# Neighbourhood bias on TensorE: from a streamed table behind a full identity to bias rows as weights with a 64-row identity streamed

## Chip, cores, metric

The kernel runs on the 8 cores of one Trainium2 chip, one program with data of its own on each. The metric is device microseconds of the slowest core, from one launch. The matrix unit is called PE or TensorE, its weight loads PEld; DVE is VectorE, ACT ScalarE, POOL GpSimd, SP SyncE.

## The reference

Four layers; in each, three attention branches (A, B, C) share one input projection, and their results are merged, projected and followed by an MLP. Only branch C has the bias in question. For its latent tokens, a grid of 16 rows by 64 columns, it is

```
s_lat = einsum('brqhd,brkhd->bhrqk', qg, kg) * scale + bias
s_ctx = einsum('brqhd,bkhd->bhrqk', qg, k_ctx) * scale
p = softmax(concat([s_lat, s_ctx]))
o = p_lat @ vg + p_ctx @ v_ctx
```

with 8 heads of 64 features, a window of 8 rows by 16 columns of keys, and a bias per head that depends on the difference of rows and of columns only (-30000 stands for "outside the window" in the kernel's table).

## The kernel before

A core holds 1,024 tokens, with features on the partitions. The attention of a layer is one stream of 216 steps (`STEPS`, 80 of A, 80 of B, 56 of C), put together by `attention_steps`, and written out engine by engine; no scheduler moves anything. A step is a tile of two heads, one on partitions 0 to 63 and one on 64 to 127, by 512 columns of scores a head. `pe_scores` (L676 on) writes them keys on partitions, queries on columns, into two PSUM banks, `2 * (i % 2) + x` for head x; ScalarE takes the exponential of both banks in one instruction (L1012, L1015) into `pring`; `pe_values` (L748) follows three steps later with matmuls of 65 columns in C (64 values and the sum). Step i may write its banks once the exponential of step i - 2 has read them (the wait on `EXP`). Between the steps `pe_fill` puts pieces of other work by the fixed plan `fill_plan`: quarters of projections (L802, L813), the modulation of the next layer (L594, 16 matmuls of one column), and transposes of finished units (L792).

C has 8 units a layer (four pairs of heads j, two halves of the queries qp), each 7 steps: two with context keys and five with latent keys, which get the bias. A latent step has two parts of 256 queries each (one key tile each). That makes 40 steps with a bias a layer, 160 in all. The first three units of a layer still have projection pieces (L802) between the steps, the other five, here called the tail, only transposes and some modulation.

The bias table of a layer is loaded by GpSimd in four pieces of 448 KB (`pool_bias`) into the free tile `nf`: for each head, 14 blocks of 64 columns, one a difference of grid rows, with a key's place on the partitions. `pe_scores` opens a step's bank with one matmul per head, weights the 128 x 128 identity `identb`, moving operand the table with a stepped view of 2 x 256 columns (L702), and the scores (L707) accumulate on top. Scores have 64 contracted rows, so the two heads' matmuls use the lower and the upper half of the array's rows; the bias matmuls use all 128.

Weights come through the ring `wring` by transfers of 768 or 1,024 KB that GpSimd issues (L1481) when TensorE has freed a slot. TensorE's own instructions come from memory too, over queue q8.

Of the kernel before, what the change touches and what calls it, by code (L numbers as in the profile page):

```python
# [17 lines left out]
DEPTH = 4  # L18
# [354 lines left out]
def build(known):  # L373
    nc = bass.Bass("TRN2", target_bir_lowering=False)
    es = ExitStack()
    with es:
        def din(name, shape):
            return nc.dram_tensor(name, list(shape), F32, kind="ExternalInput").ap()
# [14 lines left out]
        rbx_d = din("rbx", [DEPTH, 128, 8 * 896])  # L393
# [11 lines left out]
        def sb(name, shape, dt):  # L405
            return es.enter_context(nc.sbuf_tensor(name, list(shape), dt))
# [9 lines left out]
        identb = sb("identb", [128, 128], BF16)  # L416
# [21 lines left out]
        ps = es.enter_context(nc.psum_tensor("psall", [128, 8, 512], F32))  # L438
# [53 lines left out]
        def QT(mix, j, c0, c1):  # L492
            o = (QBOFF if mix == "B" else QOFF) + j * 1024
            return arena[:, o + c0: o + c1]

        def KT(mix, j, c0, c1):
            o = KBOFF if mix == "B" else KOFF + j * 1280
            return arena[:, o + c0: o + c1]
# [30 lines left out]
        def part_view(t, dims):  # L529
            return bass.AP(t.tensor, t.offset, [list(t.ap[0])] + [list(d) for d in dims])  # L530

        def ECt(h, c0, c1):
            o = h % 4 * 896
            return nf[:, :, :].rearrange("p a b -> p (a b)").bitcast(BF16)[:, o + c0: o + c1]

        def OT(c, c0, c1):
# [134 lines left out]
        def pe_scores(pe, l, i):  # L671

            st = STEPS[i]
            mix = st.mix
            if i >= 2:
                pe.wait_ge(EXP.sem, EXP.at(l, i - 2))  # L676
            else:
                for n in HEAD[-4 + 2 * i:][:2]:
                    (wait_act_read if n[0] == "V" else wait_dve_read)(pe, (n[0], l) + n[1:])
            if mix == "A" and st.qp == 0 and st.parts[0][0] == 4:  # L680
                pe.wait_ge(KRA.sem, KRA.at("P", l, "A", "k", st.j, 1))
            if st.first:
                if mix == "A":
                    pe.wait_ge(FIN.sem, FIN.at("P", l, "A", "q", st.j, st.qp))
                elif mix == "B":
                    pe.wait_ge(FIN.sem, FIN.at("P", l, "B", "q", st.j, st.qp))
                    pe.wait_ge(KRD.sem, KRD.at("P", l, "B", "k", 0, 1))
                else:
                    pe.wait_ge(EVD.sem, EVD.at("P", l, "C", "q", st.j, st.qp))
                    pe.wait_ge(KRD.sem, KRD.at("P", l, "C", "k", st.j, 1))  # L690
                if st.g == 0:
                    pe.wait_ge(s_ck[MIXES.index(mix)], 16 * (l + 1))
            cbias = mix == "C" and st.parts[0][0] < 8
            if cbias:
                if st.qp == 0 and STEPS[i - 1].parts[0][0] == 9:
                    pe.wait_ge(s_rb[st.j % 2], 16 * (2 * l + st.j // 2 + 1))
                k1, q0, _, _ = st.parts[0]
                u0 = (6 - 2 * k1 + 8 * st.qp) * 64 + q0
                for x in range(2):
                    t = ECt(2 * st.j + x, u0, u0 + 128)  # L700
                    b = bass.AP(t.tensor, t.offset, [list(t.ap[0]), [128, 2], [1, 256]])
                    pe.matmul(ps[:, 2 * (i % 2) + x, :], identb[:, :], b, start=True, stop=False)  # L702
            for kt, q0, n, o in st.parts:
                stop = not cbias or o + n == 512
                for x in range(2):
                    p = slice(64 * x, 64 * x + 64)
                    mm = pe.matmul(ps[:, 2 * (i % 2) + x, o:o + n],  # L707
                                   KT(mix, st.j, kt * 128, (kt + 1) * 128)[p, :],
                                   QT(mix, st.j, st.qp * 512 + q0, st.qp * 512 + q0 + n)[p, :], start=not cbias,
                                   stop=stop)  # L710
            mm.then_inc(SCD.sem, SCD.done((l, i)))
# [105 lines left out]
        def pe_stream(pe, l):  # L817
            for n in range(NS):
                pe_scores(pe, l, n)
                for f in FILLS[l][n]:  # L820
                    pe_fill(pe, l, f)
                if VALUES[n]:
                    pe_values(pe, l, VALUES[n])
# [683 lines left out]
        def pool_bias(pool, l, j):  # L1507

            if j >= 2:
                pool.wait_ge(SCD.sem, SCD.at(l, NA + NB + 14 * (j - 1) - 1))  # L1510
            else:
                pool.wait_ge(HTD.sem, HTD.at(l, 0, 7, 1))
            pool.dma_start(out=ECt(2 * j, 0, 1792), in_=rbx_d[l, :, j * 1792:(j + 1) * 1792]).then_inc(
                s_rb[j % 2], 16)

        def gpsimd_program(pool):
            for i, (b, _) in enumerate(WBLK):
                if b[0] == "mod" and i and WBLK[i - 1][0][0] == "kv":
                    pool.wait_ge(FIN.sem, FIN.at("v", WBLK[i - 1][0][1], "A", V_LATE[-1]))
                pool_weights(pool, b)  # L1520
                l = b[1]
                if b == ("q", 0, "A"):
                    pool.dma_start(out=permb[:, :], in_=perm_d[:, :]).then_inc(s_perm, 16)
                    pool.dma_start(out=identb[:, :], in_=ident_d[:, :]).then_inc(s_ident, 16)
                if b[0] == "kv":
                    pool.wait_ge(MMD.sem, MMD.at("V", l, "A", 2))
                    pool_context(pool, l, "A")
                if b == ("q", l, "B"):
                    pool_context(pool, l, "B")
                if b == ("q", l, "C"):  # L1530
                    pool_context(pool, l, "C")
                    pool_bias(pool, l, 0)
                    pool_bias(pool, l, 1)
                if b == ("g", DEPTH - 1, 0, 0) or b[0] == "mod" and l and b[2] == 0:
                    pool_bias(pool, l if b[0] == "g" else l - 1, 2)
                if b == ("g", l, 0, 1 if l == DEPTH - 1 else 0):
                    pool_bias(pool, l, 3)
# [113 lines left out]
def _rbx_table(rel_bias):  # L1651
    p = np.arange(128)
    ck = p % 64
    half = p // 64
    u = np.arange(14)
    cq = np.arange(64)
    dr = 13 - u[None, :] + half[:, None]
    dr_ok = (dr >= 0) & (dr <= 14)
    drc = np.clip(dr, 0, 14)
    dc = np.clip(ck[:, None] - cq[None, :] + 15, 0, 30)  # L1660
    c0 = np.clip(cq - 8, 0, 48)
    win = (ck[:, None] >= c0[None, :]) & (ck[:, None] < c0[None, :] + 16)
    g = rel_bias[:, :, drc[:, :, None], dc[:, None, :]]
    ok = dr_ok[:, :, None] & win[:, None, :]
    g = np.where(ok[None, None], g, np.float32(NEGM)).astype(np.float32)
    g = np.transpose(g, (0, 2, 1, 3, 4)).reshape(DEPTH, 128, 8 * 896)
    return np.ascontiguousarray(g)


def _prep(inputs):  # L1670
# [5 lines left out]
    perm = _perm()  # L1676
    lqb = np.ascontiguousarray(np.broadcast_to(I["lambda_qk"].reshape(1, 1024), (128, 1024)))
    rbx_s = _rbx_table(I["rel_bias"])
    rbx_p = np.zeros_like(rbx_s)
    fm_s = _fm_table(True)  # L1680
# [112 lines left out]
```

## Time and profile before

| | us |
|---|---|
| median of 3 runs (lowest, highest) | 2944.93 (2941.69, 2945.61) |
| profiled execution, its own time | 2945.96 |
| its span, slowest core (3) | 2944.9 |
| spans of the 8 cores | 2935.2 to 2944.9 |
| TensorE busy, share of the span | 2800.1 (95%) |
| ScalarE busy, share of the span | 1546.8 (53%) |

A matmul's duration in the profile is modelled and overlaps its successor's; what one costs in a row of them is read from the chain in order of time, whose pieces don't overlap. "issue" is time in which an engine waited for nothing that the profile shows. Stretches are in microseconds from the start of the span. A row of a stretch gives its bounds, its length, the busy time of PE, PEld, DVE, ACT and POOL (with the number of their instructions), TensorE's granted clock, the mean busy share of the 16 DMA engines and GB/s. A row of a group by line gives line, engine, operation, tiles, the rows by columns of the array that it uses, its shape and count, then busy us and mean ns of one, then idle time ahead of it and what ended it. A row of a DMA queue gives packets, MB and the share of the 16 engines' time.

### The profile page before, as it was taken

How to read it: one execution, taken by the hardware profiler on the slowest of the kernel's cores; microseconds unless marked ns; L12 is line 12 of the kernel's file. 1: busy time of each engine (PE TensorE's matmuls, PEld its weight loads, DVE VectorE, ACT ScalarE, POOL GpSimd, SP SyncE). 2: the span in 40 equal slices, each digit the busy share in tenths (PEclk: the TensorE clock that was granted, in tenths of full speed). 3: DMA queues.
4: the chain of work that ended last, by engine and by line, in shares of the span. 5: the costliest groups of instructions: out<-in, count | busy, mean ns of one | idle time of the engine just before them, and what ended most of it. 6: DMA issues, size and time to landing. Idle time of an engine off the chain costs nothing.

```text
span 2944.9 us, 57701 instructions; the slowest of 8 cores (2935.2 to 2944.9 us)
## 1 busy us (share of the span) xinstructions
PE 2800.1 (95%) x21024; PEld 1370.1 (47%) x21024; DVE 1328.6 (45%) x2263; ACT 1546.8 (53%) x1971; POOL 146.3 (5%) x282
## 2 busy tenths in 40 slices
PE   1899999999999999999999999999999999999998
PEld 0455544444455544444445554444444555444443
DVE  0675444531276444443146635444216654545322
ACT  2698852431279974253048897234206888624311
POOL 0000000000010000000000000000001000000000
PEclk9999999999999999999999999999999999999999
DMA  9365254354465453433446525444334751243442
GB/s 192 94 118 108 50 101 79 72 83 75 68 137 95 96 93 69 89 70 73 78 94 132 91 68 107 74 77 80 72 72 105 126 102 51 51 79 72 82 76 72
DMA packets 80748, 259.09 MB, mean 88 GB/s; under 512 B 21600, under 2 KB 30944, under 8 KB 61536
## 3 DMA queue, kind: packets, MB, share of 16 engines
q0 software_dynamic: 50912, 207.18, 41.5%
q1 hardware_dynamic: 29568, 48.23, 4.6%
q8 instruction: 182, 2.98, 0.4%
q14 instruction: 86, 0.70, 0.1%
HBM read 420.59 MB, written 41.94 MB: 157 GB/s over the span
## 4 chain that ended last, share of the span: by engine, by line
PE 86%; DVE 5%; ACT 3%; issue 3%; SPq 1%; DMA 1%; DVEq 0%; ACTq 0%
PE psall L899 15%; PE psall L886 14%; PE psall L832 11%; PE psall L748 9%; PE psall L707 8%; PE psall L802 6%; PE psall L842 6%; PE psall L870 4%; PE psall L642 3%; PE psall L813 2%; PE psall L702 2%; SPq L1545 1%; PE psall L594 1%; PE psall L792 1%; DMA xT_s<-xT 1%
## 5 line engine op out<-in xcount | busy, mean ns | idle before, releaser
L1015 ACT ACTIVATE pring<-psall,sm_s 128x1024 bf16<-128x1024 f32 x480 | 524.2, 1118 | 91.6 <-PE psall L707 84.4
L886 PE MATMUL psall<-hT_s,wring 128*128 128x512 bf16 x2048 | 454.9, 384 | 14.3 <-ACT hT_s L951 14.0
L899 PE MATMUL psall<-arena,wring 128*128 128x512 bf16 x2048 | 452.5, 379 | 0.0
L1012 ACT ACTIVATE pring<-psall 128x1024 bf16<-128x1024 f32 x384 | 390.4, 1024 | 54.2 <-PE psall L707 49.3
L748 PE MATMUL psall<-arena,pring 128*128 128x65 bf16 (+1 forms) x6912 | 408.8, 204 | 7.9 <-issue 3.2
L748 PEld LDWEIGHTS psall<-arena,pring 128*128 128x128 bf16 x6912 | 347.2, 98 | 147.1 <-issue 55.2
L832 PE MATMUL psall<-hT_s,wring 128*128 128x512 bf16 x1536 | 362.8, 379 | 0.0
L934 ACT ACTIVATE sqb<-xT_s 128x512 bf16<-128x512 f32 x144 | 89.7, 626 | 498.0 <-DVE xT_s L1404 443.7
L707 PE MATMUL psall<-arena 64*128 64x256 bf16 (+1 forms) x2560 | 339.9, 314 | 11.2 <-ACT pring L1012 6.2
L886 PEld LDWEIGHTS psall<-hT_s,wring 128*128 128x128 bf16 x2048 | 202.2, 99 | 265.1 <-issue 31.1
L1071 ACT ACTIVATE rf<-psall,sm_s 128x512 f32<-128x512 f32 x192 | 131.9, 687 | 356.8 <-PE psall L832 356.7
L899 PEld LDWEIGHTS psall<-arena,wring 128*128 128x128 bf16 x2048 | 200.4, 98 | 241.6
L1417 DVE TENSOR_TENSOR arena<-rf 128x512 bf16<-128x512 f32 x256 | 176.5, 692 | 276.3 <-ACT rf L1089 276.3
L1089 ACT ACTIVATE rf<-psall 128x512 f32<-128x512 f32 x256 | 151.7, 595 | 261.6 <-PE psall L886 257.9
L1404 DVE SCALAR_TENSOR_TENSOR xT_s<-psall,mT,xT_s 128x512 f32<-128x512 f32 x128 | 95.7, 750 | 415.4 <-PE psall L899 368.6
L802 PE MATMUL psall<-hT_s,wring 128*128 128x512 bf16 x832 | 252.3, 385 | 4.4 <-DVE arena L1336 3.7
L832 PEld LDWEIGHTS psall<-hT_s,wring 128*128 128x128 bf16 x1536 | 149.5, 98 | 178.5
L842 PE MATMUL psall<-arena,wring 128*128 128x512 bf16 x768 | 197.0, 379 | 0.0
L707 PEld LDWEIGHTS psall<-arena 64*128 64x128 bf16 x2560 | 93.3, 93 | 164.7 <-issue 118.4
L1388 DVE TENSOR_TENSOR raw<-psall,rf 128x512 f32<-128x512 f32 x128 | 88.5, 692 | 150.9 <-PE psall L842 145.5
L642 PE MATMUL psall<-hT_s,wring 128*128 128x512 bf16 x512 | 120.2, 383 | 10.3 <-ACT hT_s L951 9.5
L951 ACT ACTIVATE hT_s<-nf,mT,modA 128x512 bf16<-128x512 f32 x128 | 97.0, 804 | 48.9 <-DVE nf L1185 48.5
(108 smaller groups left out, 2360.5 us busy)
## 6 DMA issues: line engine op xcount, KB each, us to landing
wring<-w_ff POOLq DMA_DIRECT2D x64, 1024.0 KB, 9.0
wring<-w_mod POOLq DMA_DIRECT2D x48, 1024.0 KB, 13.6
wring<-w_gb POOLq DMA_DIRECT2D x48, 768.0 KB, 7.8
wring<-w_qkv POOLq DMA_DIRECT2D x28, 1024.0 KB, 9.4
nv<-stage SPq DMA_DIRECT2D x72, 256.0 KB, 2.3
nkT<-stage SPq DMA_DIRECT2D x72, 256.0 KB, 2.4
wring<-w_o POOLq DMA_DIRECT2D x8, 1024.0 KB, 9.3
nf<-rbx POOLq DMA_DIRECT2D x16, 448.0 KB, 13.0
```

The lines of the kernel that those rows point to most:

```text
L642: mm = pe.matmul(bank(name), wv[:, k, j * 128:(j + 1) * 128], hT[:, k, h * 512:(h + 1) * 512], start=k == 0, stop=k == 7)
L707: mm = pe.matmul(ps[:, 2 * (i % 2) + x, o:o + n], KT(mix, st.j, kt * 128, (kt + 1) * 128)[p, :], QT(mix, st.j, st.qp * 512 + q0, st.qp * 5 ...
L748: mm = pe.matmul(value_sums(mix, x, c), pring[:, i % NP, x, e:e + 128], V_and_one(mix, kt, st.j, x), start=st.first and opens, stop=st.las ...
L802: mm = pe.matmul(out, wv[:, k, j * 128:(j + 1) * 128], hT[:, k, h * 512:(h + 1) * 512], start=k == 0, stop=k == 7)
L832: i = pe.matmul(bank(("G", l, c, h, br)), gv[:, k, c % 2 * 128:(c % 2 + 1) * 128], hT[:, k, h * 512:(h + 1) * 512], start=k == 0, stop=k == 7)
L842: i = pe.matmul(bank(("B", l, c, h, br)), bv[:, k, c % 2 * 128:(c % 2 + 1) * 128], OT(br * 4 + k, h * 512, (h + 1) * 512), start=k == 0, s ...
L886: mm = pe.matmul(bank(("F", l, j, h)), wv[:, k, j % 4 * 128:(j % 4 + 1) * 128], hT[:, k, h * 512:(h + 1) * 512], start=k == 0, stop=k == 7)
L899: mm = pe.matmul(bank(("E", l, c, h)), wv[:, j, :], arena[:, j * 1024 + h * 512:j * 1024 + (h + 1) * 512], start=j == 0, stop=j == 31)
L1012: act.activation(out=pring[:, i % NP, :, :], in_=ps[:, 2 * (i % 2):2 * (i % 2) + 2, :], func=AF.Exp, scale=0.125).then_inc(EXP.sem, EXP.do ...
L1015: act.activation(out=pring[:, i % NP, :, :], in_=ps[:, 2 * (i % 2):2 * (i % 2) + 2, :], func=AF.Exp, bias=smc("mb", st.col), scale=0.125). ...
L1089: act.activation(out=rf[:, n % 4, :], in_=bank(("F", l, j, h)), func=AF.Relu).then_inc(EVA.sem, EVA.done(("F", l, j, h)))
L1417: dve.tensor_tensor(out=arena[:, j * 1024 + h * 512:j * 1024 + (h + 1) * 512], in0=rf[:, n % 4, :], in1=rf[:, n % 4, :], op=ALU.mult).then ...
```

## The change

The table is transposed on the host: a query's column (0 to 63) now lies on the partitions, head 0 of a pair on partitions 0 to 63 and head 1 on 64 to 127, and the free axis holds 14 blocks of 128 keys. A block of 64 partitions by 128 keys is now the weights, and a 64 x 64 block of the identity on the same partitions is streamed: the product puts the bias, keys on partitions, into 64 columns of the bank. A step takes 8 such matmuls a head (two key tiles by four rows of queries), the two heads in turn, where it took one. The bytes of the table, its load and its wait stay.

```diff
-                k1, q0, _, _ = st.parts[0]
-                u0 = (6 - 2 * k1 + 8 * st.qp) * 64 + q0
-                for x in range(2):
-                    t = ECt(2 * st.j + x, u0, u0 + 128)
-                    b = bass.AP(t.tensor, t.offset, [list(t.ap[0]), [128, 2], [1, 256]])
-                    pe.matmul(ps[:, 2 * (i % 2) + x, :], identb[:, :], b, start=True, stop=False)
+                for kt, q0, _, o in st.parts:
+                    for r in range(4):
+                        u = 6 - 2 * kt + 8 * st.qp + q0 // 64 + r
+                        for x in range(2):
+                            p = slice(64 * x, 64 * x + 64)
+                            pe.matmul(ps[:, 2 * (i % 2) + x, o + r * 64:o + r * 64 + 64],
+                                      bias_table(st.j, u * 128, u * 128 + 128)[p, :], identb[p, p],
+                                      start=o == 0 and r == 0, stop=False)
...
-            pool.dma_start(out=ECt(2 * j, 0, 1792), in_=rbx_d[l, :, j * 1792:(j + 1) * 1792]).then_inc(
+            pool.dma_start(out=bias_table(j, 0, 1792), in_=rbx_d[l, :, j * 1792:(j + 1) * 1792]).then_inc(
...
-    g = np.transpose(g, (0, 2, 1, 3, 4)).reshape(DEPTH, 128, 8 * 896)
+    g = np.transpose(g.reshape(DEPTH, 4, 2, 128, 14, 64), (0, 2, 5, 1, 4, 3)).reshape(DEPTH, 128, 8 * 896)
```

TensorE's order in a quiet unit of the first layer, before: values (L748), bias (L702), scores (L707), a quarter of a projection (L802).

```order
L748 MATMUL psall<-arena,pring 128x65 x8
L702 MATMUL psall<-nf,identb 128x512 x2
L707 MATMUL psall<-arena 128x256 x4
L802 MATMUL psall<-hT_s,wring 128x512 x2
L702 MATMUL psall<-nf,identb 128x512 x2
```

The same place after the change (lines below the edit are two higher: scores L709, projection L804, values L750).

```order
L750 MATMUL psall<-arena,pring 128x65 x8
L702 MATMUL psall<-identb,nf 128x64 x16
L709 MATMUL psall<-arena 128x256 x4
L804 MATMUL psall<-hT_s,wring 128x512 x2
L702 MATMUL psall<-identb,nf 128x64 x16
```

Nothing has changed places; two rows of 512 columns have become sixteen of 64, each with its weight load, and the bias now stands on the scores' side of the turn from 128 rows to halves.

TensorE's order in the tail of the first layer, before, where a bias follows scores with nothing between.

```order
L702 MATMUL psall<-nf,identb 128x512 x2
L707 MATMUL psall<-arena 128x256 x4
L702 MATMUL psall<-nf,identb 128x512 x2
L707 MATMUL psall<-arena 128x256 x4
L748 MATMUL psall<-arena,pring 128x65 x16
```

The same place after the change.

```order
L702 MATMUL psall<-identb,nf 128x64 x16
L709 MATMUL psall<-arena 128x256 x4
L702 MATMUL psall<-identb,nf 128x64 x16
L709 MATMUL psall<-arena 128x256 x4
L750 MATMUL psall<-arena,pring 128x65 x16
```

Before, the two rows in the middle go from halves to 128 rows and back; after, four rows in a row have the same shape. Such a place comes 16 times in the program, four a layer.

## Rows read from the trace of the kernel before

**Rows 1.** The page: busy time by engine, and the chain that ended last.
```profile
PE 2800.1 (95%) x21024; PEld 1370.1 (47%) x21024; DVE 1328.6 (45%) x2263; ACT 1546.8 (53%) x1971; POOL 146.3 (5%) x282
...
PE 86%; DVE 5%; ACT 3%; issue 3%; SPq 1%; DMA 1%; DVEq 0%; ACTq 0%
```

**Rows 2.** Busy time by engine in stretches of core 3, columns as explained above.
```profile
335.90:354.00 18.10, 18.10 (x196) 8.24 (x192) 9.98 (x18) 13.07 (x13) 0.32 (x1) 1.00 0.05 17
366.80:410.00 43.20, 40.30 (x595) 20.89 (x596) 21.58 (x42) 33.29 (x33) 3.17 (x6) 1.00 0.84 140
...
1792.60:1834.50 41.90, 39.81 (x591) 20.38 (x588) 21.85 (x42) 33.74 (x33) 3.17 (x6) 1.00 0.75 139
2506.00:2546.00 40.00, 36.66 (x464) 17.27 (x461) 21.34 (x37) 33.54 (x33) 1.59 (x3) 1.00 0.28 53
1094.30:1105.60 11.30, 10.08 (x158) 5.25 (x156) 6.72 (x13) 8.64 (x9) 0.53 (x1) 1.00 0.99 161
```

**Rows 3.** Groups by line and form, whole span.
```profile
L707 PE MATMUL psall<-arena 64*128 64x512 bf16 x896 | 176.9, 389 | 11.2 <-ACT pring L1012 6.2 <-ACT pring L1015 2.2 <-issue 1.3
...
L702 PE MATMUL psall<-nf,identb 128*128 128x512 bf16 x320 | 94.9, 377 | 7.4 <-ACT pring L1012 5.0 <-ACT pring L1015 2.5
...
L707 PEld LDWEIGHTS psall<-arena 64*128 64x128 bf16 x2560 | 93.3, 93 | 164.7 <-issue 118.4
```

**Rows 4.** Chain in order of time, quiet unit: start us, us, what.
```profile
347.50 0.25 PE psall L748 x8
347.75 0.43 PE psall L702 x2
```

**Rows 5.** Chain in order of time, tail, a modulation piece.
```profile
372.72 0.38 PE psall L594 x16
```

**Rows 6.** Timeline of weight loads, 339.2 to 339.5: start, us, engine, what.
```profile
339.25 0.11 PEld L707 LDWEIGHTS psall<-arena 64*128 64x128 bf16 x4 [0.42 <-issue]
```

**Rows 7.** Chain in order of time, tail of the first layer.
```profile
395.22 1.08 issue
...
397.02 0.33 PE psall L707 x4
397.35 0.54 PE psall L702 x2
```

**Rows 8.** Chain in order of time, tail, released by ScalarE.
```profile
385.39 0.59 PE psall L702 x2
```

**Rows 9.** The page: DMA queue of the instructions: packets, MB, share of 16 engines.
```profile
q8 instruction: 182, 2.98, 0.4%
```

**Rows 10.** DMA queues in 366.8 to 410.
```profile
q0 software_dynamic: 1016, 5.76, 82.0%
...
q8 instruction: 5, 0.08, 0.7%
```

**Rows 11.** Chain in order of time, tail of the second layer.
```profile
1095.72 0.85 issue
```

**Rows 12.** q8 in 393.8:393.95, 399.9:400.05, 1094.3:1094.4, 1100.2:1100.3, 1105.5:1105.6 (five).
```profile
q8 instruction: 1, 0.02, 38.3%
...
q8 instruction: 1, 0.02, 54.4%
...
q8 instruction: 1, 0.02, 56.9%
...
q8 instruction: 1, 0.02, 57.6%
...
q8 instruction: 1, 0.02, 57.2%
```

**Rows 13.** Timeline of POOL, 384 to 404: issues of weight transfers.
```profile
384.76 0.53 POOL L1481 DMA_DIRECT2D wring<-w_gb  x1 [7.88 <-PE psall L594]
393.43 0.53 POOL L1481 DMA_DIRECT2D wring<-w_gb  x1 [8.14 <-PE psall L594]
```

More of the change, by code:

```diff
@@ L530, in part_view, with bias_table @@
             return bass.AP(t.tensor, t.offset, [list(t.ap[0])] + [list(d) for d in dims])
-        def ECt(h, c0, c1):
-            o = h % 4 * 896
+        def bias_table(j, c0, c1):
+            o = j % 2 * 1792
             return nf[:, :, :].rearrange("p a b -> p (a b)").bitcast(BF16)[:, o + c0: o + c1]
```

## The prediction

> **What bounds the kernel now.** I read the page first: TensorE is busy 95% of the span, and the chain that ended last runs 86% through it, 5% through VectorE and 3% through ScalarE [rows 1]. So what TensorE sheds, the kernel mostly sheds, if nothing else takes its place. Then the stretches of branch C, one per layer. In its first part (335.9 to 354) TensorE never idles, and ScalarE, which takes the exponentials, is busy 13.07 of 18.10 us [rows 2]. In its tail (366.8 to 410), where few projection pieces stand between the steps, TensorE is busy 40.30 of 43.20 us and ScalarE 33.29 [rows 2]. Next the groups by line and form, for what one matmul costs where it follows others, and last the chain in order of time, piece by piece, because a modelled duration of 377 ns (L702, [rows 3]) overlaps its successor and is no cost.
>
> **What the bias costs now.** It is 320 matmuls of 512 columns, two a step, 160 steps [rows 3]. In the chain the two take 0.43 us wherever TensorE is the limit, 216 ns each: head after head [rows 4]. The two heads' scores do otherwise. 896 matmuls of 64 rows by 512 columns are busy 176.9 us, 395 ns for a pair where one alone lasts 389 [rows 3]. A pair that used the rows of the array in halves thus costs one matmul.
>
> **What the new form costs.** Sixteen matmuls a step, each with a weight load of its own, streaming 64 columns. Nearest rows: the values' matmuls, 65 columns and a 128-column load each, take 0.25 us for 8, 31 ns each [rows 4]; the modulation's, one column and a 128-column load each, take 0.38 us for 16, 24 ns each [rows 5]. If the heads run side by side, 8 pairs take 0.25 us. If they don't, 16 take 16 x 24 to 16 x 31 ns, 0.38 to 0.50 us, about what is there now. I take side by side: the scores' four loads are busy only 0.11 us together, with 93 ns for one [rows 3, 6], so the loads of the two halves overlap as well, and not only their streams. The trace has no small matmul in halves that follows another closely, which is why the second case keeps a chance of one in four, with its variants. Side by side saves 0.43 - 0.25 = 0.18 us a step, 160 x 0.18 = 28.8 us.
>
> **The turn of the array's shape.** Going between 128 rows and halves costs time: a bias that stands right behind scores takes 0.54 in the chain, not 0.43, so 0.11 a turn [rows 7]. In an ordinary step the turn is only moved, from bias-to-scores to values-to-bias. In the 16 places (4 a layer) where the bias stands right behind scores, both turns go: 16 x 0.22 = 3.5 us. Together 32.3 us. Where ScalarE's exponential releases the bias (L702 then 0.59 in the chain, [rows 8]), the bias is in the loop too, so the saving isn't lost there; and ScalarE's 33.29 us are below the 37 us that the tail would shrink to.
>
> **The table and its load.** The same bytes into the same tile, transposed on the host; the wait for it stays in the same place. Nothing.
>
> **What the change adds that has no line: instructions.** 2,560 matmuls for 320, so 2 x 2,240 = 4,480 more instructions on TensorE, with their loads. They come over queue q8, 182 packets of 2.98 MB [rows 9]: 16 KB each, and 21,024 matmuls over 182 are 115.5 matmuls a packet, with loads and waits. In the tail 5 packets came in 43.2 us [rows 10]. After it needs (595 + 25 x 14) / 115.5, about 8. In the same stretch the weights' queue q0 keeps the 16 DMA engines 82% busy [rows 10]. Does this bite already? Yes: the chain has 1.08 us of "issue" at 395.22, in the tail, and 0.85 at 1095.72 [rows 7, 11]. In both places a packet of q8 started at 393.8 to 393.95 and at 1094.3 to 1094.4 [rows 12], and the work resumed where the pieces end, at 396.30 and 1096.57, some 2.4 us behind it. TensorE had run out of instructions because the packet started late. In the quiet first part, DMA share 0.05 [rows 2], nothing of that kind is seen.
>
> How fast can packets come while the engines are full? Behind the two stops the next ones started 6.1 us (393.8 to 399.9), 5.9 us and 5.3 us later (1094.3, 1100.2, 1105.5) [rows 12], the DMA share over 1094.3 to 1105.6 being 0.99 [rows 2]. I take their mean, 5.8. The tail without any stop would shrink from 42.5 us (the mean of the first and the third layer's, 43.2 and 41.9, [rows 2]; there are three such) by 25 x 0.18 + 4 x 0.22 = 5.4 to 37.1 us, which asks for a packet every 4.6 us. With a DMA share of 0.79 (between 0.84 and 0.75, [rows 2]) I price a packet at 0.79 x 5.8 + 0.21 x 4.6 = 5.55 us; 8 make 44.4 us, 7.3 more than 37.1. Three layers: 22 us. The last layer's tail has a DMA share of 0.28 [rows 2], the other units of C are quiet or have projections between the steps; I charge nothing there.
>
> The Trainium skill speaks against this charge. "Runtime: NRT & Kernel Launch", section "Instruction fetch mechanics", says that instructions are refilled in blocks of 16 KiB over a DMA queue of the sequencer's own, and that the cost of crossing a block is mostly hidden. By that rule the charge would be 0 and the time that of the first rival below. The two stops of this trace disagree, and the block size agrees with 16 KB a packet.
>
> **Sum.** The profiled execution took 2945.96 us (span 2944.9), 1.0 above the median of 2944.93. 2945.96 - 32.3 + 22 = 2935.7: **2936 us**. The ends of the unknown terms: a stop price of 0 gives 2914. Its upper end is one packet for each of the weights' transfers, which in the tail are issued 8.7 us apart [rows 13]: 8 x 8.7 = 69.6 us for a tail instead of 42.5, three times 27.1, less the 5.4 of the last tail and 15 x 0.18 x 4 = 10.8 of the first three units: 3011. No row shows starts that far apart with instructions running out, so this end stands for little.
>
> **Rivals.**
> 1. Packets are hidden after all (they are asked for early enough, or get in between the weights' packets): 2914 to 2926. For it: only 5 packets in 43 us, one stop a tail. Against: the need nearly doubles. Chance 0.16.
> 2. The heads don't run side by side in this form, 0.38 to 0.50 us a step: -8 to +11 us, less 3.5 for the turns, and the tails then last 42.5 - 0.9 and -1.3 to +1.8 us, 40.3 to 43.4, against the packets' 44.4, so 1 to 4 us of stops in each of three. Together 2937 to 2966, middle 2950. For it: every row of closely following small matmuls is in full rows. Against: the overlap of loads in [rows 6]. Chance 0.20.
> 3. Slower, side by side, by packets alone: the mechanism is a packet that queues behind a whole weight transfer. It decides when eight packets in a tail take more than 37.1 + 32.3 / 3 = 47.9 us, 6.0 us each, only a little over my 5.55 and within the spacings seen. From there 2946 to 3011, most of it under 2970. For it: 5.9 and 6.1 are among three spacings. Against: while TensorE stands, weights are not asked for either, and the engines get free. Chance 0.20.
> 4. Weight loads cost by their columns and do not hide: PEld's 93 ns for one [rows 3], 16 in a row 1.49 us against 0.43, so +1.06 x 160 = +170 us, 3115. Against: 16 loads of 128 columns with their matmuls took 0.38 us in [rows 5]. Chance 0.02. The Trainium skill has this rule in "TensorE: Matmul & The Clock Gate", section "LDWEIGHTS (loading the stationary operand)": P / 1.2 ns for P columns, 107 ns here. By that figure it would be an estimated 1.7 us a step; the row of 24 ns for load and matmul disagrees for loads that follow each other.
>
> **Numbers.** My forecast, side by side and about two thirds of it eaten by instruction supply, 2926 to 2946: chance 0.42. About 0.2%, 5.9 us, is what a measurement tells from no change. Faster holds the forecast below 2939 (0.31), rival 1 (0.16) and a little of rival 2: 0.48. Same (2939 to 2951) holds the rest of the forecast but for its upper edge, and the middle of rival 2: 0.20. Slower: 0.32. The range 2914 to 2970 leaves out the far part of rival 3, rival 4 and what lies below rival 1.
>
> **What the profile after would show.** Step by step: the bias piece of the chain 0.25 us for 16 in the quiet units (right), or 0.4 to 0.5 (rival 2), or over 1 (rival 4). Scores right behind the bias without the turn, 0.22 instead of 0.33. The first three units shrink by 15 x 0.18 = 2.7 us a layer whatever the packets do. q8 near 200 packets. In the tails "issue" pieces of 1 to 3 us in the middle of bias or values, 4 to 8 a layer in the first three layers and near none in the last. The prediction is wrong if the tails of the first three layers end up below 40 us or over 48, or if the bias piece is not near 0.25.

## The result and the profile after

| | before | after |
|---|---|---|
| median of all four executions | 2945.27 us | 2968.94 us |
| median of the three that are compared | 2944.93 us | 2967.71 us |
| ratio, 95% interval | | 1.008 (1.0057 to 1.0103) |
| profiled execution: time, span of the slowest core | 2945.96, 2944.9 (core 3) | 2965.17, 2964.1 (core 2) |

The change makes the kernel 0.8% slower, some 23 us in the compared medians and 19 us between the two profiled executions. The time lies in the range that was given, but on the other side of "before" from the forecast of 2936. (Executions in which one die had a lower clock throughout are left out of every comparison; of before_pieces and before_halves, below, two executions each remain, which are given singly in place of a ratio.)

First the step itself. The chain that ended last, in order of time, in the first units of C in the first layer (start us, us, what):

```profile
338.18 0.34 PE psall L702 x16
338.52 0.22 PE psall L709 x4
```

The sixteen bias matmuls take 0.34 us and the scores behind them 0.22, 0.56 together; before it was 0.43 and 0.33 [rows 4, 7]. In the records eight pairs start 29 ns apart, and the two heads of a pair 3 ns. The first pair starts 0.13 us behind the last of the values, which themselves follow one another every 0.03, and the first scores start only 26 ns behind the last bias matmul. So the piece is 0.24 for the bias and 0.10 for the turn of the array's shape, which now lies ahead of the bias. So 0.20 us a step is saved. The group by line and form:

```profile
L702 PE MATMUL psall<-identb,nf 64*128 64x64 bf16 x2560 | 72.5, 200 | 10.5 <-issue 6.8 <-ACT pring L1014 2.9 <-ACT pring L1017 0.5
```

The new group is busy 72.5 us, the old one was 94.9 [rows 3]. The page has TensorE busy 10.7 us less than before, yet "issue" has grown from 3% to 4% of the chain [rows 1]:

```profile
PE 2789.4 (94%) x23264; PEld 1407.9 (47%) x23264; DVE 1329.3 (45%) x2263; ACT 1545.6 (52%) x1971; POOL 146.4 (5%) x282
...
q8 instruction: 199, 3.26, 0.4%
...
PE 85%; DVE 5%; issue 4%; ACT 3%; DMA 1%; SPq 1%; DVEq 0%; ACTq 0%
```

Now where the time went. C's steps, from the first scores to the last, in the four layers. The columns: stretch, us, busy time of TensorE, of its loads, VectorE, ScalarE and POOL with their instructions, granted TensorE clock (1.00 is 2.4 GHz, 0.50 is 1.2), DMA share, GB/s. The kernel before, core 3:

```profile
333.80:409.40 75.60, 71.94 (x922) 35.38 (x922) 37.62 (x70) 57.60 (x56) 4.76 (x9) 1.00 0.64 106
...
2472.50:2545.30 72.80, 68.67 (x797) 32.16 (x794) 37.33 (x65) 57.89 (x56) 2.64 (x5) 1.00 0.28 57
sum 297.90, PE 283.83 PEld 137.97 DVE 150.26 ACT 231.40 POOL 16.91; mean PE 70.96 PEld 34.49 DVE 37.56 ACT 57.85 POOL 4.23
```

After, core 2:

```profile
334.60:414.60 80.00, 70.90 (x1483) 45.95 (x1482) 37.52 (x70) 57.45 (x56) 4.75 (x9) 0.87 0.61 103
1051.30:1134.70 83.40, 70.27 (x1483) 45.10 (x1482) 37.27 (x69) 57.48 (x56) 4.75 (x9) 0.90 0.53 97
1775.20:1856.90 81.70, 72.57 (x1483) 46.52 (x1482) 37.63 (x70) 57.71 (x56) 4.76 (x9) 0.85 0.56 100
2493.20:2564.00 70.80, 62.90 (x1355) 39.52 (x1354) 36.98 (x65) 57.10 (x56) 2.65 (x5) 0.95 0.30 60
sum 315.90, PE 276.64 PEld 177.09 DVE 149.40 ACT 229.73 POOL 16.91; mean PE 69.16 PEld 44.27 DVE 37.35 ACT 57.43 POOL 4.23
```

C grew by 18.0 us of the span's 19.2. Each of the first three layers got longer, the last one 2 us shorter. TensorE is busy less and stands still more: 39.3 us against 14.1 (stretch less busy time). And the clock, at 1.00 in all four stretches before (the second and third, 75.0 and 74.5 us, read like the first), is below it in all four after.

The chain in the tail of the first layer shows both losses in one piece:

```profile
369.29 0.57 PE psall L750 x15
369.86 2.38 issue
372.24 0.19 PE psall L750
372.44 0.35 PE psall L702 x16
...
374.02 0.54 PE psall L702 x15
374.56 0.43 PE psall L709 x4
374.99 0.56 PE psall L750 x8
```

TensorE stops for 2.38 us in the middle of a group of values, 15 of 16 done, with nothing to wait for. A packet of instructions started in the window 369.8 to 369.95, and work resumed some 2.4 us later, as at the two stops of before [rows 7, 11, 12]. Then, from 373.8 on, every piece takes 1.6 to 2.2 times as long: bias 0.54 for 0.34, scores 0.43 for 0.22, values 0.56 for 0.25. The stretch 373.8 to 384.0:

```profile
373.80:384.00 10.20, 9.22 (x170) 6.19 (x168) 1.29 (x4) 6.58 (x7) 1.05 (x2) 0.50 1.00 162
```

The granted clock is 0.50, the lower level of 1.2 GHz. In the second layer's tail the chain has four such stops:

```profile
1086.24 2.19 issue
...
1093.51 2.89 issue
...
1101.54 2.49 issue
...
1120.98 3.61 issue
```

and the last layer, to which the prediction charged nothing, has one as long, `2535.38 3.60 issue`. Around it:

```profile
2533.00:2536.60 3.60, 1.97 (x61) 1.36 (x59) 1.26 (x3) 3.06 (x3) 0.00 (x0) 1.00 0.95 145
2539.00:2545.00 6.00, 6.00 (x95) 3.89 (x96) 1.99 (x3) 3.58 (x4) 0.00 (x0) 0.53 0.81 167
```

The share of the DMA engines over that tail was 0.28 in the trace before [rows 2], but here, where the packet was due, it is 0.95.

Last the packets in the tail, its stretch 363.8 to 414.6, and the DMA queues in it (packets, MB, share):

```profile
363.80:414.60 50.80, 43.14 (x952) 29.72 (x952) 21.80 (x43) 34.77 (x34) 3.17 (x6) 0.80 0.74 125
```

```profile
q0 software_dynamic: 1052, 5.94, 71.1%
...
q8 instruction: 8, 0.13, 1.1%
```

Eight packets, as forecast, where five came before [rows 10], but 50.8 us for them: 6.35 each. (The half clock's time is in that.) The same five units of the second and third layers, also with eight packets each, took 7.0 and 6.8 us a packet:

```profile
1078.90:1134.70 55.80, 42.72 (x952) 28.93 (x952) 22.44 (x43) 35.28 (x35) 3.17 (x6) 0.85 0.64 116
1802.70:1856.90 54.20, 45.13 (x955) 30.41 (x952) 22.80 (x44) 35.61 (x35) 3.17 (x6) 0.78 0.67 121
```

### The profile page after: what moved, and what is told of

It reads as the page before. It is cut to its first block, busy times and chain, and to the rows that moved or that the text cites. A ratio compares the mean times of both kernels' runs of the same rounds, so it can differ in the third digit from the quotient of the medians.

```text
span 2964.1 us, 62181 instructions; the slowest of 8 cores (2952.6 to 2964.1 us)
## 1 busy us (share of the span) xinstructions
PE 2789.4 (94%) x23264; PEld 1407.9 (47%) x23264; DVE 1329.3 (45%) x2263; ACT 1545.6 (52%) x1971; POOL 146.4 (5%) x282
## 4 chain that ended last, share of the span: by engine, by line
PE 85%; DVE 5%; issue 4%; ACT 3%; DMA 1%; SPq 1%; DVEq 0%; ACTq 0%
PE psall L901 15%; PE psall L888 14%; PE psall L834 11%; PE psall L750 9%; PE psall L709 8%; PE psall L804 6%; PE psall L844 6%; PE psall L872 4%; PE psall L642 3%; PE psall L815 2%; PE psall L702 2%; PE psall L594 1%; SPq L1547 1%; DMA xT_s<-xT 1%; PE psall L794 1%
## 5 line engine op out<-in xcount | busy, mean ns | idle before, releaser
L750 PE MATMUL psall<-arena,pring 128*128 128x65 bf16 (+1 forms) x6912 | 416.7, 206 | 22.4 <-issue 16.9
L750 PEld LDWEIGHTS psall<-arena,pring 128*128 128x128 bf16 x6912 | 353.2, 99 | 165.3 <-issue 71.8
L709 PE MATMUL psall<-arena 64*128 64x256 bf16 (+1 forms) x2560 | 348.8, 322 | 14.9 <-ACT pring L1014 7.3
L804 PE MATMUL psall<-hT_s,wring 128*128 128x512 bf16 x832 | 253.1, 386 | 4.3 <-DVE arena L1338 3.7
L709 PEld LDWEIGHTS psall<-arena 64*128 64x128 bf16 x2560 | 97.6, 95 | 100.8 <-issue 54.4
```

Source lines behind the costliest of these rows:

```text
L709: mm = pe.matmul(ps[:, 2 * (i % 2) + x, o:o + n], KT(mix, st.j, kt * 128, (kt + 1) * 128)[p, :], QT(mix, st.j, st.qp * 512 + q0, st.qp * 5 ...
L750: mm = pe.matmul(value_sums(mix, x, c), pring[:, i % NP, x, e:e + 128], V_and_one(mix, kt, st.j, x), start=st.first and opens, stop=st.las ...
L804: mm = pe.matmul(out, wv[:, k, j * 128:(j + 1) * 128], hT[:, k, h * 512:(h + 1) * 512], start=k == 0, stop=k == 7)
```

## The experiments

Two theories stood at the start. **S**: TensorE runs out of instructions, because their packets queue behind the weights' transfers. **T**: the new matmuls themselves are dear in the tails, whatever the transfers do. In the measured lines below a time is the median of the executions that are compared, and a ratio is to the kernel before, timed beside it on the same chip. The kernels called thin leave most of a transfer out, so what they compute is not the reference's result.

**after_thin**: the weights nearly gone.

```diff
+            if kind == "g" or kind == "mod" and (l or b[2] >= 4):
+                n = 64
+                src = src[:, 0:64]
             pool.dma_start(out=wring[:, sl, 0:n], in_=src).then_inc(w_a[sl], 16)
```

> The changed kernel with the transfers of the modulation's and the merge's weights (w_mod but for the first four, w_gb) cut to 64 of 4096 or 3072 columns; TensorE's instructions are the same, the rest of the slot holds stale weights, so the numbers computed are not the reference's. Theory S (instruction supply: the tails of C stop because packets of q8 start late behind weight traffic): no stops in the tails, C's steps keep their 0.20 us gain, so this is 28 to 36 us below before_thin, and some 50 to 60 below the changed kernel (2969), near 2910. Theory T (the tails are slow by the form itself: turns, PSUM, the wait for ScalarE): the tails keep their 48 us, and this stays 15 us or more above before_thin.

Measured: 2930.52 us, ratio 0.9938 (0.9923 to 0.9953). The same instructions that cost 23 us now save 17. That speaks against T, and before_thin, next, against what is left of it. A few stops were left. One on core 6 turned out to be the cleanest look at the clock. In its chain, `380.03 2.39 issue`; then these two stretches:

```profile
380.00:382.40 2.40, 0.03 (x1) 0.00 (x0) 1.28 (x3) 0.35 (x1) 0.00 (x0) 0.77 0.03 7
383.00:391.30 8.30, 8.30 (x148) 5.40 (x144) 3.45 (x7) 5.97 (x6) 0.53 (x1) 0.50 0.04 4
```

DMA is at 0.04 in the second, TensorE is busy all of it, 8.30 of 8.30, and the clock is 0.50. No transfer, no wait: half clock alone makes these 148 matmuls take so long.

**before_thin**: the same edit to the kernel before.

> The control: the kernel before with the same transfers cut, numbers not the reference's. Both theories: a few us below before, 2935 to 2943, for the stop or two of about 1 us that a tail has and the waits for weights at a layer's start; tails of 41 to 42 us in each layer.

Measured: 2941.6 us, ratio 0.9978 (0.9967 to 0.9989). So the thinner transfers by themselves are worth some 6 us, and the changed form 11 on top (2941.6 to 2930.5), where T had it 15 above. The direction bears out S; the size of the expected 28 to 36 doesn't, which left the question of what the remaining stops wait behind.

**after_thin2**: the bias tables of the last two head pairs thinned as well.

```diff
-            pool.dma_start(out=bias_table(j, 0, 1792), in_=rbx_d[l, :, j * 1792:(j + 1) * 1792]).then_inc(
+            n = 64 if j >= 2 else 1792
+            pool.dma_start(out=bias_table(j, 0, n), in_=rbx_d[l, :, j * 1792:j * 1792 + n]).then_inc(
```

> The changed kernel with its weight transfers of w_mod and w_gb cut to 64 columns as in after_thin, and besides the bias tables of the last two head pairs of each layer cut to 64 columns (their output is not the reference's: those parts of the weights and tables are stale). It asks what the few stops of TensorE wait behind that after_thin kept in C (at 379.8, 408.8, 1089.9, 1797.5 and 2501.8 us of core 6, 7 to 11 us in sum) and with them the half granted clock that followed. Theory S (instructions arrive late behind whatever large transfer fills the DMA engines): the 448 KB tables are the other large transfer in C, so the stops at those places go, every layer's C takes 69.5 to 71 us in sum of its 40 steps, and the time is 2914 to 2922 us, 8 to 16 below after_thin. Rival (TensorE's instructions come too slowly by themselves at this rate, whatever else moves): the stops stay, 2928 to 2933 us.

Measured: 2917.1 us, ratio 0.9922 (0.989 to 0.9953); seven executions lie within 2913.5 to 2918.3, and an eighth at 2952.1 widens the interval. The tables were what the rest waited behind: over the eight cores, TensorE stands for more than 1 us in C and starts again 2.1 to 2.6 us behind a packet's start 10 to 14 times a core after the change (20.5 to 31.7 us), 0 to 2 times before it, and never here. The profiled execution is the one at 2952.1, whose cores 4 to 7 have spans of 2927 to 2951 us; the rows are of core 1, span 2914.8. The last stretch of C, and the sum of the four:

```profile
2449.00:2514.60 65.60, 60.77 (x1356) 38.29 (x1354) 36.97 (x65) 57.08 (x56) 2.64 (x5) 1.00 0.06 16
sum 270.40, PE 252.62 PEld 162.70 DVE 148.88 ACT 228.34 POOL 16.92; mean PE 63.16 PEld 40.68 DVE 37.22 ACT 57.08 POOL 4.23
```

This is the change with its bill taken away: 270.4 us for C, clock 1.00. It lets the loss be split. The same matmuls are busy 276.6 us after and 252.6 here: 24.0 us are half clock. Idle time is 39.3 against 17.8: 21.5 us are waiting, 18.4 of them in the first three layers and 3.1 in the last. The sum of before_thin is the other half of the comparison (its tables still move whole, but on this core C has no stop for instructions over 0.5 us and clock 1.00 in all four layers):

```profile
sum 295.80, PE 278.88 PEld 137.74 DVE 150.10 ACT 231.32 POOL 16.92; mean PE 69.72 PEld 34.43 DVE 37.53 ACT 57.83 POOL 4.23
```

The form alone saves 295.8 - 270.4 = 25.4 us, not 32.3. Of the missing 6.9, nearly all lie in the tails: up to the transposes that open them the four layers' C saves 10.3 us of the 10.8 forecast, behind that 15.1 of 21.5. The chain of after_thin2 there:

```profile
1082.44 1.03 ACT pring L1014
...
1083.58 1.03 ACT pring L1014
...
1084.75 0.41 PE psall L702 x16
```

Exponentials in a row set the pace. In the second layer's tail they make 36% of the chain here and 18% in before_thin; a bias hidden beside them saves nothing.

**before_pieces**: the old full-row bias, cut into sixteen matmuls of 64 columns.

```diff
-                for x in range(2):
-                    t = ECt(2 * st.j + x, u0, u0 + 128)
-                    b = bass.AP(t.tensor, t.offset, [list(t.ap[0]), [128, 2], [1, 256]])
-                    pe.matmul(ps[:, 2 * (i % 2) + x, :], identb[:, :], b, start=True, stop=False)
+                for o in (0, 256):
+                    for r in range(4):
+                        for x in range(2):
+                            u = u0 + o // 2 + r * 64
+                            pe.matmul(ps[:, 2 * (i % 2) + x, o + r * 64:o + r * 64 + 64], identb[:, :],
+                                      ECt(2 * st.j + x, u, u + 64), start=o == 0 and r == 0, stop=False)
```

> The kernel before, its table and its full 128-row identity as weights, but the 512 columns of a head streamed as eight matmuls of 64 columns, each with its weight load: the changed kernel's count of instructions (16 a step) without its array form. 16 x 29 ns = 0.47 us against 0.43 costs 160 x 0.04 = 6 us. Theory S: the instructions alone starve the tails, so 35 to 60 us above before, 2980 to 3005, with q8 at 199 packets and stops 2.2 to 2.5 us behind a packet's start. Theory T: 6 us and no more, 2951.

Measured: 2986.05 and 2987.92 us, 38 to 40 above before. The chain in a quiet unit and the sum over C, core 1:

```profile
348.79 0.47 PE psall L703 x16
```
```profile
sum 333.60, PE 305.30 PEld 212.93 DVE 150.70 ACT 232.07 POOL 16.91; mean PE 76.33 PEld 53.23 DVE 37.67 ACT 58.02 POOL 4.23
```

The bias costs 0.04 us a step more than the 0.43 of before, 6.4 us over 160 steps. C grew by 35.7. The remaining 29 come with the count of instructions alone; table, layout and array shape are those of before. This is the second leg of S.

**after_apart**: head 0's eight matmuls, then head 1's.

```diff
-                for kt, q0, _, o in st.parts:
-                    for r in range(4):
-                        u = 6 - 2 * kt + 8 * st.qp + q0 // 64 + r
-                        for x in range(2):
+                for x in range(2):
+                    for kt, q0, _, o in st.parts:
+                        for r in range(4):
+                            u = 6 - 2 * kt + 8 * st.qp + q0 // 64 + r
```

> The changed kernel with the same 16 bias matmuls a step, head 0's eight first and then head 1's eight, so that neighbours no longer lie in different halves of the array's columns. Theory A (the gain of a step comes of two 64-column tiles that run side by side): a step's bias takes 16 x 29 ns = 0.46 us plus the turn of 0.10, 0.56 in place of 0.34; 160 steps at +0.22 are +35 us, and since TensorE asks for its instructions more slowly, a few of the stops go, up to 15 us: 2988 to 3006 us. Rival (the small matmuls are cheap whatever their order): 2965 to 2972 us, bias 0.34 as before.

Measured: 2980.1 us, ratio 1.0124 (1.0104 to 1.0144); below the range of theory A, above the rival's. (The expectation speaks of halves of the columns; the rows say 64 rows by 128 columns, so they are halves of the rows.) The chain shows why it came between:

```profile
347.97 0.38 PE psall L702 x13
348.36 0.03 PE psall L709
348.39 0.06 PE psall L702 x2
348.44 0.22 PE psall L709 x3
```

0.69 us a step for bias and scores, not 0.78 (0.56 + 0.22) nor 0.56. Head 0's first scores matmul starts before head 1's last bias matmuls. In the records of that step head 1's first matmul, the ninth in program order, starts 21 ns before the sixth: TensorE runs ahead in the other half by about four matmuls, so half of the overlap survives. 160 x 0.13 = 21 us more by that, and 12 were measured; the stops of over 1 us in C behind late packets are fewer, 7 to 10 a core and 15 to 22 us in place of 10 to 14 and 20 to 32. That they are fewer because the instructions are used up more slowly is likely, not shown. So the heads do run side by side, and the order of issue is worth 0.13 us a step.

**mixed**: the changed form only for head pair 0 (all layers) and for pairs 1 and 3 of the last layer; elsewhere the form of before.

```diff
+def rows_form(l, j):
+    return j == 0 or l == DEPTH - 1 and j != 2
```

> The new form only where weight traffic is thin: the first pair of heads of every layer (two quiet units), and pairs 1 and 3 of the last layer; elsewhere the old form and the old layout of the table. Theory S: the quiet units gain 10 x 0.17 to 0.20 us a layer, the last layer some 5, together 10 to 13 us: 2932 to 2936, below both kernels. Theory T: the form costs wherever it stands, so no gain.

Measured: 2947.05 us, ratio 0.9995 (0.9985 to 1.0006): no gain, where S had 10 to 13 us. The quiet units gained as meant, but the chain in the first layer's tail, which has the old form, now shows on core 2:

```profile
378.84 2.35 issue
...
382.64 0.99 PE psall L765 x16
383.64 0.85 PE psall L711 x2
```

L711 is the old bias, 0.85 for 0.43; L765 are the values, 0.99 for 0.50. The extra instructions ahead of the tail moved the place in the program where a packet ends, and the packet now became due where the DMA engines were busy (share 0.98 over 375.0 to 378.8). One stop of 2.35 us with half clock behind it eats what two units gave: C took 76.4, 72.6, 77.4 and 68.2 us in the four layers, for 75.6, 75.0, 74.5 and 72.8 before. That is 3.3 us less in sum, and the rest of the span is 4.8 longer; there a stop of 1.59 us in before, shown further below, has its like in one of 2.74 at 2301.73.

**after_halves** and **before_halves**: can a packet slip in if weight transfers are shorter?

```diff
-            pool.dma_start(out=wring[:, sl, 0:n], in_=src).then_inc(w_a[sl], 16)
+            k = PIECES(b)
+            for i in range(k):
+                if i:
+                    pool.wait_ge(w_a[sl], 16 * (WLANDED[b] - k + i))
+                pool.dma_start(out=wring[:, sl, n * i // k:n * (i + 1) // k],
+                               in_=src[:, n * i // k:n * (i + 1) // k]).then_inc(w_a[sl], 16)
```

> The changed kernel with each transfer of w_g and w_mod issued as two of half the columns, the second once the first has landed; bytes and matmuls are the same. Theory S in its form that packets of instructions queue behind the descriptors already issued: a packet waits for half a transfer at most, so the stops in the tails of C fall from 33 to 41 us a core to 15 to 22, few are over 2 us, so the half clock goes back toward before's: 2935 to 2952 us. Rival B (it is the engines' busy share that delays the packets, not how the transfers are cut): nothing or little changes, 2962 to 2972 us. Rival W (weights come late for the projections, since two round trips of about 2 us take the place of one): slower than 2972, with waits at the projections' weights.

> The kernel before with each transfer of w_g and w_mod issued as two of half the columns, the second once the first has landed. It prices the cut without the changed bias. Theory S: before has only 3 to 8 us of stops a core, so the cut gives back at most those and a little clock: 2936 to 2945 us, and after_halves minus before_halves lies between -15 and +8 us. Rival B: 2943 to 2948 us, difference +20 to +26. Rival W: over 2950 us.

Measured: after_halves 2962.83, ratio 1.0069 (1.0049 to 1.0089), in rival B's range and no better than after within the intervals. before_halves 2963.69 and 2966.36, some 20 us slower than before: rival W, though by a road that wasn't foreseen. The chain in before_halves, core 2, and POOL's issues:

```profile
398.61 7.26 DMA nf<-rbx
...
406.00 1.01 PE psall L712 x2
```
```profile
389.47 0.53 POOL L1495 DMA_DIRECT2D wring<-w_mod  x1 [8.13 <-DMA wring<-w_mod]
...
398.61 0.54 POOL L1528 DMA_DIRECT2D nf<-rbx  x1
```

POOL, waiting for the first half to land, holds up what it has to issue next, and the bias table of the last head pair comes too late; TensorE waits 6.6 us for it. In after_halves the same table is waited for at the same place. So these two say little of S: the cure brought a stall of its own, and whether packets wait behind a whole transfer or only get a small share of busy engines stays open. What before_halves does show is that a wait for data is followed by the lower clock too: behind this one the bias takes 1.01 for 0.43, and over 406.0 to 410.9 the clock is 0.68.

```profile
406.00:410.90 4.90, 4.90 (x43) 1.84 (x44) 0.96 (x3) 2.39 (x3) 1.07 (x2) 0.68 0.52 80
```

**last** and **last_plus**: the changed form only where it was seen to pay.

```diff
 def rows_form(l, j):
-    return j == 0 or l == DEPTH - 1 and j != 2
+    return l == DEPTH - 1 and j != 2
```

> The form of the kernel before everywhere except the last layer, where head pairs 0, 1 and 3 of C have the changed form (table and matmuls). In the last layer of mixed, which is built the same, C's steps took 67.7 to 68.9 us against 72.8 before, with no stop over 1 us; the packets in the first three layers are those of before. Theory S: about 5 us saved and nothing paid: 2939 to 2942 us, ratio about 0.998. Rival (the stops depend on where TensorE's stream is cut, and the changed last layer finds new ones): 2944 to 2950 us.

> As last, and besides head pair 0 of the second layer in the changed form. In mixed the C steps of the second layer took 72.5 to 72.8 us against 74.2 to 74.9 before, and 4 us were lost between the first layer's C and the second's, which has the old form here. Theory S: 2937 to 2940 us, 2 below last. Rival: the extra instructions shift the later stream by part of a packet and a stop elsewhere eats the 2 us: equal to last or above it.

Measured: last 2943.83 against 2947.57, ratio 0.9988 (0.9978 to 0.9997): some 3 to 4 us, the only version here with the full computation that beats before, and by little. Its last layer's C, core 1:

```profile
2472.50:2540.30 67.80, 62.84 (x1215) 36.58 (x1214) 36.90 (x65) 57.42 (x56) 2.64 (x5) 1.00 0.33 62
```

67.8 for 72.8. last_plus 2947.5, ratio 0.9999 (0.9989 to 1.0009): the rival's outcome. On core 3 the second layer's C takes 72.6 us, but the third's, whose code is that of before, takes 77.9 with this in its chain:

```profile
1802.13 2.23 issue
```

## Why the prediction was wrong

**Right:** that the two heads run side by side (0.24 of the forecast 0.25 for the bias pieces, with the turn of 0.10 counted in its piece); the scores without the turn, 0.22; 199 packets for "near 200"; eight packets in a tail for five; stops in the middle of bias or values, ending some 2.4 us behind a packet's start. The prediction's own sign of being wrong, tails over 48 us in the first three layers, came true: 50.8, 55.8 and 54.2. The outcome is that of rival 3, slower by packets alone, which had a chance of 0.20 and decides at 6.0 us a packet: the tails took 6.35 to 7.0. But its account holds only half: without the 24.0 us of half clock, a term that it doesn't have either, C would have come out shorter than before by an estimated 6.0 us (24.0 less the 18.0 by which it grew). That it had the right side of "before" is in part luck.

**The step that failed** is the charge for instructions, which counts TensorE's waiting and puts its clock at nothing: "I price a packet at 0.79 x 5.8 + 0.21 x 4.6 = 5.55 us; 8 make 44.4 us, 7.3 more than 37.1. Three layers: 22 us", and for the last layer "I charge nothing there". By the stretches of C, before and after, with and without the transfers:

| us, over the four C | forecast | measured |
|---|---|---|
| saved by the form | 32.3 | 25.4 (295.8 to 270.4) |
| lost by late instructions, more than before | 22 | 43.4 (315.9 - 270.4, less 297.9 - 295.8) |
| of it half clock | 0 | 24.0 |
| of it waiting | 22 | 19.4 (21.5, less the 2.1 of before) |
| net | -10.3 | +18.0 |

The difference of 28.3 and 1.2 us outside C lead from the forecast's 2935.7 to the 2965.2 of the profiled execution. The clock adds 24.0 of the 28.3 and the saving 6.9; the waiting, 2.6 under the charge, takes that much back. So the charge for waiting was near in sum, and wrong in where it put it. The three errors one by one:

1. The clock was left out. Most stops of over 1.5 us behind a packet (59 of 74 in C, over the eight cores) are followed by 3 to 10 us at 0.50 of the clock. The 24.0 us of longer busy time alone are more than the whole charge. In C the trace before doesn't show it: the stops there, 1.08 and 0.85 us, left the clock at 1.00 [rows 2, 7, 11]. But it does show it ahead of the last layer's C, where on core 3 a packet started at 2307.2 to 2307.35 and work resumed at 2309.62:

```profile
2308.03 1.59 issue
```

```profile
2310.10:2313.40 3.30, 3.30 (x23) 1.75 (x21) 1.29 (x2) 1.22 (x2) 0.53 (x1) 0.50 0.83 109
```

So the missing term could have been read before the change, from a stop for instructions with half clock behind it. The Trainium skill, "TensorE: Matmul & The Clock Gate", section "HAM oscillation — how this bites in real kernels", describes a kernel in which each wait for a transfer puts the work behind it at half clock; the stretch behind the late table in before_halves, 0.68 over 4.9 us, agrees. The stretch at 0.50 in after_thin shows the same behind a stop for instructions. So a stop should have been priced at its length and at a part of the work behind it again.

2. The charge went by mean shares of the DMA engines over a stage. That priced the last layer's tail, share 0.28 [rows 2], at nothing. Its longest stop, 3.60 us, came where the share was 0.95, and the layer lost 3.1 us by waiting and 2.1 by the clock (62.90 busy for 60.77). A packet is late by what moves at the moment when it is due. The first three layers waited 18.4 us, not 22. That a packet took 6.35 to 7.0 us in their tails and not 5.55 doesn't contradict this: the time at half clock is in those lengths.
3. The saving was counted in full in the tails, with the argument that ScalarE's busy time, 33.29 us [rows 2], is under the 37 that a tail would shrink to. A sum of busy times doesn't decide that; there are runs of exponentials in the tail that set the pace for some microseconds, and a bias beside them is free already. That is nearly all of the 6.9 us.

Without any charge the forecast would have been 2914, further off still. In after_thin2, where nothing large moves, no charge is right: eight packets came in 40.6 us of tail and the clock stayed at 1.00.

```profile
1070.70:1111.30 40.60, 36.54 (x959) 25.39 (x957) 22.48 (x44) 35.12 (x35) 3.17 (x6) 1.00 0.05 6
```

That fetching instructions is mostly hidden, as the Trainium skill has it in "Runtime: NRT & Kernel Launch", section "Instruction fetch mechanics", agrees with this stretch, and disagrees with the tail after, where q0 keeps the DMA engines 71% busy.

**What stays open:** how a packet waits. Packets in the tails start 3.8 to 8.6 us apart, and no run here separates a queue behind issued transfers from a small share of busy engines. In after_thin, where the remaining transfers stand apart, 26 stops of over 1 us are left in C on the eight cores, and each one's packet started during a transfer or at most 0.4 us behind its end; that ties the stops to the transfers and fits both readings. It was not tried to bring fewer weights into the tails by moving the modulation's products to another stage. Which stops the clock answers to is open too: on core 2 it fell within 1 to 2 us of the end of the stops of 2.38 and 2.89 us at 369.86 and 1093.51, and within 1 us of the end of one of 1.56 at 385.25, but not behind the 2.19 us at 1086.24.

## What to carry to other kernels

Instructions are traffic. Before a matmul is replaced by many small ones, count the instructions, divide by those in a packet, and look where the packets will fall due against the large transfers, at that moment and not on average; a stall of a few microseconds costs again through TensorE's clock, here more than the stalls themselves (24.0 us beside 21.5). Where a small edit shifts a long unrolled program, time it as a whole: moving the packets' edges made stages slower whose code was unchanged (the third layer's C in last_plus, 77.9 us for 74.5).

## What the runs showed of the hardware

- Two matmuls of 64 rows that stand in different halves of the array's rows start 3 ns apart, and a pair of 64 streamed columns takes 29 ns. Issued eight and eight instead of alternating, the second half still starts about four matmuls early.
- A matmul of 64 columns in full rows with its own weight load takes 0.47 / 16 = 29 ns when they follow each other.
- Going from values (128 rows) to bias (64) costs 0.10 us once in a step: 0.13 us from start to start, where values follow one another every 0.03. Going on from bias to scores, both in 64 rows, costs nothing (26 ns from start to start).
- Work resumes some 2.4 us after the start of the packet, with the DMA engines full or idle: at 372.24 in the change, where their share was 0.98, and at 382.42 in after_thin, with a share of 0.03 over 380.0 to 382.4.
- Behind most stops of over 1.5 us the granted clock is 0.50 for 3 to 10 us, and the pieces of TensorE's chain take 1.4 to 2.2 times as long (modulation 0.52 for 0.38, values 0.56 for 0.25); it comes back while the same work goes on.
